# Matmuls of one unit in another order: two accumulation banks taken in turn, in the row mode and the 256-column mode

## The edit

In the modes "feat" and "tok" the loops inside one unit change places: first `kk`, then the three passes, and innermost the banks. In "tok" the banks alternate first, second; in "feat" the order is `b4` 0, 2, 1, 3, which is first, second, first, second bank. The matmuls are the same in number, operands and target; the sums of each bank are taken in the same order. `acc_done` of each bank is still raised by the last matmul into it.

```diff
                 elif mode == "feat":
-                    for b4 in range(4):
-                        b = 2 * pair + b4 // 2
-                        for kk in range(2):
-                            kt = 2 * u + kk
...
-                            for m, (l, r) in enumerate(passes(w, h)):
+                    for kk in range(2):
+                        kt = 2 * u + kk
+                        h = (HHI[:, 0, kt, :], HLO[:, 0, kt, :])
+                        for m in range(3):
+                            for b4 in (0, 2, 1, 3):
+                                b = 2 * pair + b4 // 2
+                                w = (WHI[:, s, kk, b4 * P:(b4 + 1) * P], WLO[:, s, kk, b4 * P:(b4 + 1) * P])
+                                l, r = passes(w, h)[m]
                                 o = nc.tensor.matmul(ACC[b][:, (b4 % 2) * SEQ:(b4 % 2 + 1) * SEQ], l, r,
...
-                        if b4 % 2:
-                            done.append((b, o))
+                                if kk == 1 and m == 2 and b4 % 2:
+                                    done.append((b, o))
...
                 else:
-                    for t in range(NT):
-                        b = 2 * pair + t
-                        for kk in range(2):
...
-                            for m, (l, r) in enumerate(passes(h, w)):
+                    for kk in range(2):
+                        kt = (2 * u + kk + turn) % KT
+                        w = (WHI[:, s, kk, 0:n], WLO[:, s, kk, 0:n])
+                        for m in range(3):
+                            for t in range(NT):
+                                b = 2 * pair + t
+                                h = tuple(H[:, kt, t * P:(t + 1) * P] for H in left(kt0))
+                                l, r = passes(h, w)[m]
                                 o = nc.tensor.matmul(ACC[b][:, 0:n], l, r, start=first and kk == 0 and m == 0,
                                                      stop=last and kk == 1 and m == 2)
-                        done.append((b, o))
+                                if kk == 1 and m == 2:
+                                    done.append((b, o))
```

More of the change, by code:

```diff
@@ L542, in unit @@
                 elif mode == "feat":
-                    for b4 in range(4):
-                        b = 2 * pair + b4 // 2
-                        for kk in range(2):
-                            kt = 2 * u + kk
-                            w = (WHI[:, s, kk, b4 * P:(b4 + 1) * P], WLO[:, s, kk, b4 * P:(b4 + 1) * P])
-                            h = (HHI[:, 0, kt, :], HLO[:, 0, kt, :])
-                            for m, (l, r) in enumerate(passes(w, h)):
+                    for kk in range(2):
[6 more added lines that the diff above has]
+                                l, r = passes(w, h)[m]
                                 o = nc.tensor.matmul(ACC[b][:, (b4 % 2) * SEQ:(b4 % 2 + 1) * SEQ], l, r,
@@ L563, in unit @@
                 else:
-                    for t in range(NT):
-                        b = 2 * pair + t
-                        for kk in range(2):
-                            kt = (2 * u + kk + turn) % KT
-                            h = tuple(H[:, kt, t * P:(t + 1) * P] for H in left(kt0))
-                            w = (WHI[:, s, kk, 0:n], WLO[:, s, kk, 0:n])
-                            for m, (l, r) in enumerate(passes(h, w)):
+                    for kk in range(2):
[6 more added lines that the diff above has]
+                                l, r = passes(h, w)[m]
                                 o = nc.tensor.matmul(ACC[b][:, 0:n], l, r, start=first and kk == 0 and m == 0,
                                                      stop=last and kk == 1 and m == 2)
-                        done.append((b, o))
+                                if kk == 1 and m == 2:
+                                    done.append((b, o))
                 if last:
```

## What the kernel has to compute

```python
shift, scale, gate = jnp.split(sc @ w_ada[l] + b_ada[l], 3, axis=-1)
zx = hx @ w_in[l]
...
return jnp.concatenate([y_a, y_b], axis=-1) @ w_out
...
proj = h @ w_in                                  # even layer
y = jnp.concatenate([ya, yb], axis=-1).astype(x.dtype) @ w_out
cq, ck, cv, cg = jnp.split(h @ w_in, 4, axis=-1) # odd layer
y = (oc * jax.nn.silu(cg.astype(jnp.float32))).astype(x.dtype) @ w_out
```

## Baseline

| | |
|---|---|
| runs of the kernel before | 2173.76, 2175.99, 2176.02 us (median 2175.99) |
| span of the profiled execution | 2172.8 us, from its first to its last instruction |
| time of the profiled execution itself | not recorded beside its span |
| TensorE (PE) busy | 95% of the span, 11008 matmuls |
| weight loads (PEld) | 78% |
| VectorE (DVE) / ScalarE (ACT) | 60% / 52% |
| mean granted TensorE clock | 0.986 |
| DMA | 352 MB, mean 162 GB/s |

### One profiled run, no edit

The page is one execution under the profiler, slowest core; times in us unless marked ns, Lnnn a source line. Parts: engine busy times, 40 slices in busy tenths (PEclk is TensorE's granted clock), DMA queues, the critical chain, the costliest instruction groups (busy, mean ns, idle before and its releaser), DMA issues.

```text
span 2172.8 us, 29164 instructions
## 1 busy us (share of the span) xinstructions
PE 2058.0 (95%) x11008; PEld 1699.8 (78%) x11008; DVE 1297.9 (60%) x1748; ACT 1126.7 (52%) x1576; POOL 80.1 (4%) x72
## 2 busy tenths in 40 slices
PE   4889999998999999998997999999998999999999
PEld 1445788888888888886886998788887998898887
DVE  4886665577555667755445589846655444444554
ACT  5776342234454455565445665456644466566642
POOL 0000000000001010100000034000000000000000
PEclk8999999999999999999998999999999999999999
DMA  8986322235664444454665535444554655555554
GB/s 318 313 302 207 117 87 78 78 97 171 206 175 136 136 126 125 136 156 152 216 189 151 153 112 164 128 154 120 156 186 149 178 162 165 157 160 157 167 180 159
DMA packets 183037, 352.00 MB, mean 162 GB/s; under 512 B 13944, under 2 KB 16384, under 8 KB 182016
## 3 DMA queue, kind: packets, MB, share of 16 engines
q1 hardware_dynamic: 182128, 350.08, 52.2%
q10 hardware_dynamic: 784, 0.22, 0.0%
HBM read 348.16 MB, written 2.10 MB: 161 GB/s over the span
## 4 chain that ended last, share of the span: by engine, by line
PE 84%; DVE 8%; ACT 4%; issue 2%; DMA 1%; SPq 0%; ACTq 0%; DVEq 0%; PEldq 0%
PE acc L571 47%; PE acc L550 12%; PE acc L539 12%; DVE w_lo L1773 3%; DVE w_lo L1720 2%; PE side L816 1%; PE side L918 1%; PE side L807 1%; DVE conv L1821 1%; DMA raw_first<-in_w_ada 1%; PE side L946 1%; PE side L697 1%; PE side L792 1%; ACT w_hi L1140 1%; PE acc L560 1%
## 5 line engine op out<-in xcount | busy, mean ns | idle before, releaser
L1720 DVE TENSOR_TENSOR w_lo<-raw,w_hi 128x1024 fp32r<-128x1024 f32 (+2 forms) x552 | 669.1, 1218 | 574.3 <-ACT w_hi L1115 568.4
L1115 ACT CAST w_hi<-raw 128x1024 fp32r<-128x1024 f32 (+2 forms) x552 | 565.5, 1031 | 569.1 <-PE acc L571 383.8
L571 PE MATMUL acc<-w_hi,h_hi 128*128 128x512 f32 (+1 forms) x1312 | 525.5, 401 | 15.3 <-DVE w_lo L1720 10.4
L571 PE MATMUL acc<-w_hi,h_lo 128*128 128x512 f32 (+1 forms) x1312 | 510.5, 389 | 0.0
L571 PE MATMUL acc<-w_lo,h_hi 128*128 128x512 f32 (+1 forms) x1312 | 509.6, 388 | 0.0
L571 PEld LDWEIGHTS acc<-w_hi,h_hi 128*128 128x128 f32 x1312 | 247.8, 189 | 71.7 <-issue 16.3
L571 PEld LDWEIGHTS acc<-w_hi,h_lo 128*128 128x128 f32 x1312 | 247.3, 188 | 52.4
L571 PEld LDWEIGHTS acc<-w_lo,h_hi 128*128 128x128 f32 x1312 | 247.9, 189 | 45.8
L550 PE MATMUL acc<-h_hi,w_hi 128*128 128x256 f32 x896 | 259.6, 290 | 12.4 <-DVE w_lo L1720 9.8
L550 PE MATMUL acc<-h_lo,w_hi 128*128 128x256 f32 x896 | 254.5, 284 | 0.0
L550 PE MATMUL acc<-h_hi,w_lo 128*128 128x256 f32 x896 | 254.5, 284 | 0.0
(11 more groups left out here) (351 smaller groups left out, 2414.6 us busy)
## 6 DMA issues: line engine op xcount, KB each, us to landing
raw<-in_w_in SPq DMA_DIRECT2D x186, 512.0 KB, 3.8
raw<-in_w_in_odd SPq DMA_DIRECT2D x128, 512.0 KB, 3.6
raw<-in_w_in_even SPq DMA_DIRECT2D x96, 512.0 KB, 3.6
raw_first<-in_w_ada SPq DMA_DIRECT2D x72, 512.0 KB, 5.3
raw<-in_w_out SPq DMA_DIRECT2D x64, 512.0 KB, 4.5
raw<-in_w_out_even SPq DMA_DIRECT2D x32, 512.0 KB, 3.9
raw<-in_w_out_odd SPq DMA_DIRECT2D x32, 512.0 KB, 4.4
raw<-in_w_ada SPq DMA_DIRECT2D x24, 512.0 KB, 5.3
```

The lines of the kernel that those rows point to most:

```text
L571: o = nc.tensor.matmul(ACC[b][:, 0:n], l, r, start=first and kk == 0 and m == 0, stop=last and kk == 1 and m == 2)
L1115: act.copy(WHI[:, u % 4, :, 0:n], RAW[:, u % 4, :, 0:n]).then_inc(hi_ready, 1)
L1720: dve.tensor_tensor(WLO[:, u % 4, :, 0:n], RAW[:, u % 4, :, 0:n], WHI[:, u % 4, :, 0:n].bitcast(F32), ALU.subtract).then_inc(lo_ready, 1)
```

## A guess before measuring

The prediction took the number of matmuls times TensorE's starting pace, plus a few standstills, as the bound. Pace 0 and six delays summing to 3.9 us, added to the 2175.99 us median, gave 2179.9 us; range 2176.0 to 2183.0.

## Measured

The edit hardly moved the run time (+0.15%).

Twenty runs of each kernel: before 2176.03 us (median), with the change 2178.96 us. The ratio is 1.0015, with a 95% interval of 1.0009 to 1.0022, which is 3.3 us more (2.0 to 4.8); the two medians alone are 2.9 apart. The forecast was 2179.9 and "no change that can be told, close to the upper edge". Nearly all of what follows is about whether the reasons were right, since a number of this size can come out by accident. The profiled execution of the changed kernel has a span of 2178.0 us; the numbers of its lines are those of before plus 1 to 3.

What follows compares the result with a forecast made beforehand.

Steps and rivals of the forecast that it cites:

- The pace: Dense products: matmuls alternating banks start neither sooner nor later, 228 ns at 512 columns, 119 at 256; effect 0.
- Both ends of the bounds: Limits for the pace of the dense products: 109 us gained at most, 64 us lost at most.
- The six terms: Added time: end of program +0.60, O2 +0.21, O1 +0.58, AQ +0.50, BF0 +1.32, BF1 +0.70; sum 3.9 us.
- The end of O1: ScalarE's squares of the second bank come later, and the norm and next transposes wait for them: +0.58 us.
- The cover: Gates of M and S: three already split units hide the delay, costed at nothing; 4.4 us if gone.
- the six places: Ends of the program, O2, O1, AQ, BF0 and BF1, where an eviction stands in TensorE's wait; together 3.9 us.
- A: Dense products: the pace improves with alternating banks; all of it 2071 us, a fifth 2158; chance 0.06.
- D: Dense products: pace worsens by shared operand or bank change, 2193 to 2244 us, or clock suffers, 2234; chance 0.04.
- E: Whole kernel: the change does not do what it says; excluded beforehand, no size or chance given.
- C: Late first bank hidden except at the ends of O3, O2, O1 (0.60, 0.21, 0.58): 2177.4 us; chance 0.14.
- the chains at BF0, BF1 and AQ: From the later evictions there to TensorE's waits, delays pass through: +1.32, +0.70 and +0.50 us.
- B: More half-clock stretches after BF0, BF1 or AQ, or cover gone: 2181.1 to 2182.9 us; chance 0.29.

Runs made afterwards that it cites:

- experiment 1: Against the kernel before: first kernel, new order in all units but each chunk's last, ratio 0.9998; second kernel, in the last units alone, 1.0019.
- experiment 4: Kernel before, but the wide mode takes its four banks in turn for every pass; ratio 1.0031 to the kernel before, +6.7 us.
- Experiment 6: One execution each: kernel before with new order only in O2's last units, 2175.91 us; changed kernel with old order there, 2178.65 us.

## Afterwards

### Why the prediction was right

**The pace, 0.** Right, and now shown directly: unbroken stretches are equal to 0.01 us, and the first kernel of experiment 1, with the new order in nearly all units, has a ratio of 0.9998. The step across the change of bank in the earlier trace rows was the right row to go by. Both ends of the bounds, 109 us of gain and 64 us of loss, are out. The Trainium skill ("TensorE: Matmul & The Clock Gate", Back-to-back issue gap) has N / 2.4 + 2.5 ns for the gap of isolated matmuls, some 216 ns at 512 columns; the trace shows 227 with and without alternation, so the bank is not what keeps this kernel from that figure.

**The six terms.** The sum was 3.9 and the traces show 4.1. Five terms hold within 0.06 us. The end of O1 was mis-sized: forecast 0.58, measured 0.72. I had taken the second square of ScalarE as what comes last, at 0.81 behind the first. But VectorE's two products `o` follow the squares one by one: they started at 1178.60 and 1179.54, 0.94 apart and not 0.8, since the second waits for the first to end (0.69, and 0.24 idle), the second 1.96 us behind the last matmul's start where it had been 1.25 (1177.73 less 1176.48). The norm waits for that.

**The cover.** Nothing was the right price for the gates of M and S, by the rows of both engines' waits above, and for the other evictions: outside the six places and the stretches at half clock the distances of the matmuls agree to a few tenths of a us.

**The rivals.** A, D and E are excluded. C would have left only the three ends without other work (1.4 to 1.6 us); the chains at BF0, BF1 and AQ had no slack, as read. In B the price was wrong at one of its places: it took 1.5 us for the stretch at half clock behind 1403.79, from the matmuls alone, where 0.26 is what it cost, as shown with the result. Of its mechanism, B said that the longer waits at the last three places bring on one more stretch at half clock. It is not shown: the stretches move between executions of the same kernel by as much. Behind AQ, one of its places, the first profile of the changed kernel has none where the kernel before has one. Behind O2 the changed kernel even gained, 1.58 us in both its traces. A clock term of either sign was not in the sum, and it is of the size of the difference between 4.1 at the places and 3.3 in time (2.0 to 4.8). Since 4.1 lies in that interval, the times don't require it. The Trainium skill ("TensorE: Matmul & The Clock Gate", A second HAM failure mode), on a kernel that cycled through banks, had been weighed against the change; no oscillation came, the granted clock was 0.986 in both profiles, with 9 stretches at half clock before and 11 after.

**What can be told.** The prediction called 0.2% the limit of what can be told from no change. Twenty runs of each did better: the interval, 2.0 to 4.8 us, leaves out zero. The change is small, but it is slower. That the median of 2178.96 came within 1 us of 2179.9 is in part luck, since the interval of the difference alone is 2.8 us wide; the terms in the traces are the better witness.

### What to carry to other kernels

Between neighbouring matmuls the choice of bank is free; at the end of an accumulation it is not: interleaved banks are all ready last, one behind the other lets the first be emptied beside the second's matmuls. The price is not a matter of the loop but of who waits: nothing where a second set of banks and some prepared units stand between, 1.2 to 1.6 us a time where the next chunk follows at once into the same banks (experiment 4), 0.2 to 1.3 where a chain without slack begins at the eviction. The Trainium skill ("Perfetto Trace Analysis", Matmuls) advises to rotate banks between accumulation groups so that an eviction runs beside the next group's matmuls; experiment 4 shows what is lost when the rotation is put inside the groups instead. An effect of 0.2% is read from the distances in two traces, matmul by matmul, and confirmed by times only in sum.

### What was unexpected of the hardware

The places of the half-clock stretches differ between executions of one program: around 1300 us granted clocks of 0.96 and 0.83 in two profiles of the kernel before, 2.6 us apart. A stretch can cost much less than its matmuls suggest: 0.26 us behind AQ, where another engine was next in line. And behind the end of O2 the clock came back earlier in all six traces whose row mode had any last unit in the new order (a granted clock of 0.88 to 0.92 over the 18 us, against 0.77 to 0.81 in the eight without). Experiment 6 shows that the time of arrival orders the traces as well; which of the two it is, no run decides.
